# Output projection of a hybrid layer: the second half of its columns computed as seven block products

### Which function is being tuned?

```python
def reference(x, pre_norm_gain, w_in, w_pool, pool_scale, w_out, post_norm_gain):
    # x: (1, 512, 2048) float32; w_out: (2048, 2048)
    hn = _rmsnorm(h, pre_norm_gain[layer])
    proj = jnp.einsum('bsd,de->bse', hn, w_in[layer])
    ...
    y_a = ... * jax.nn.silu(g_a)      # stick-breaking attention, 8 heads x 128
    y_b = ... * jax.nn.silu(g_b)      # multi-scale pool, 4 groups x 256
    mix = jnp.concatenate([y_a, y_b], axis=-1)             # (1, 512, 2048)
    out = jnp.einsum('bse,ed->bsd', mix, w_out[layer])
    h = h + _rmsnorm(out, post_norm_gain[layer])
```

### Which lines change?

Column blocks 0 and 1 stay plain (block 1 now steps through its weights in half chunks of 128x1024, two K tiles each). Blocks 2 and 3 together are computed as seven products, each of 256 tokens, 1024 rows of K and 512 columns: two token tiles, eight K tiles, three matmuls, so 48 matmuls a product. The steps (`LATE`) are 8 plain ones of 24 matmuls and 28 of 12.

- Three sums of blocks of `mix` (operands 1, 2, 3) are formed and split, tile pair by tile pair, from the end of block 0's weight chunks on; operands 0, 4, 5 and 6 are blocks of `mix` as they are.
- Weight sums of products 1 and 4 are formed by an accumulating transfer issued by GpSimd; those of products 2 and 6 by VectorE.
- Partial results are kept, joined and subtracted on ScalarE and VectorE (`kept`, `joined`) between the steps.
- Token tiles 2 and 3 are complete before products 3 and 5 end: ScalarE scales them by rstd, and the residual is added by a transfer that accumulates `x` onto them. Token tiles 0 and 1 come last, with the residual added on VectorE as before.
- The weight halves run through ten slots, with three slots for the high part; some buffers are laid elsewhere for them. The load of the post gain moves behind block 0.

```diff
+PAIRS = KH // 2
+LATE = [("plain", q) for q in range(2 * PAIRS)]
+LATE += [(p, q) for q in range(PAIRS) for p in (0, 1, 2, 6)]
+LATE += [(3, 0)] + [(4, q) for q in range(PAIRS)] + [(3, q) for q in range(1, PAIRS)]
+LATE += [(5, q) for q in range(PAIRS)]
+LATE_STEPS = len(LATE)
+LATE_SLOTS = 10
+TAIL_ROWS = (0, 1)
...
@@ sync @@
-            for j in range(RAW_SLOTS, OUT_HALVES + RAW_SLOTS):
-                sp.wait_ge(o_split, j - RAW_SLOTS + 1)
-                load_half(j)
+            sp.wait_ge(o_chunk_done, KK)
+            sp.dma_start(post_gain_rows[:, :],
+                         post_gain.partition_broadcast(P)).then_inc(rows_gain_loaded, 16)
+            load_late(RAW_SLOTS)
+            load_late(RAW_SLOTS + 1)
+            sp.wait_ge(s_split, 3 * PAIRS)
+            load_late(RAW_SLOTS + 2)
+            for t in range(LATE_SLOTS, LATE_STEPS + 2 * len(TAIL_ROWS)):
+                sp.wait_ge(late_done, t - LATE_SLOTS + 1)
+                load_late(t)
...
@@ scalar @@
+            def late_hi_of(t):
+                kind, q = LATE[t]
+                if kind == 1:
+                    act.wait_ge(late_t1[q], 16)
+                elif kind == 4:
+                    act.wait_ge(late_t3[q], 16)
+                elif kind in (2, 6):
+                    act.wait_ge(late_summed, 2 * q + (2, 6).index(kind) + 1)
+                else:
+                    act.wait_ge(raw_loaded[late_slot(t)], TURN["late", t])
+                if t < HI_SLOTS:
+                    act.wait_ge(step_done, STEPS)
+                    if t == HI_SLOTS - 1:
+                        act.wait_ge(s_split, 3 * PAIRS)
+                else:
+                    act.wait_ge(late_done, t - HI_SLOTS + 1)
+                act.activation(hi_slot(t), late_raw(t), ACT.Copy).then_inc(late_hi_done, 1)
...
+            def rows_scale(s):
+                act.wait_ge(out_rstd_ready, s - 1)
+                for dc, b in ((1, 0), (3, 1)):
+                    act.wait_ge(rows_free, rows_count(s, dc))
+                    part = rows_part(s, b * QUARTER, (b + 1) * QUARTER)
+                    act.activation(part, part, ACT.Copy,
+                                   scale=out_rstd[:, s:s + 1]).then_inc(rows_scaled, 1)
...
@@ vector @@
+            def s_sums(q):
+                ...
+                a11, a21 = mix_pair(q, 0, 0), mix_pair(q, 0, 1)
+                dve.tensor_tensor(sum_pair(o_sum[0]), mix_pair(q, 1, 1), a21,
+                                  ALU.subtract).then_inc(s_summed, 1)
+                dve.wait_ge(s_summed, 3 * q + 1)
+                dve.scalar_tensor_tensor(sum_pair(o_sum[1]), sum_pair(o_sum[0]), -1.0, a11,
+                                         ALU.mult, ALU.subtract).then_inc(s_summed, 1)
+                dve.tensor_tensor(a21, a11, a21, ALU.subtract).then_inc(s_summed, 1)
...
+            for q in range(PAIRS):
+                s_sums(q)
+                s_lo_of(q, 1)
+                s_lo_of(q, 2)
+            for q in range(PAIRS):
+                s4_sums(q)
+                s_lo_of(q, 3)
+                if q < 2:
+                    late_lo_of(q)
...
+            for t in range(LATE_STEPS - 2):
+                if LATE[t + 2][0] == 1:
+                    late_sum(2, LATE[t + 2][1])
+                if LATE[t + 2][0] == 2:
+                    late_sum(6, LATE[t + 2][1])
+                late_lo_of(t + 2)
...
@@ gpsimd @@
+            for q in range(PAIRS):
+                add_late(1, q)
+            for q in range(PAIRS):
+                add_late(4, q)
...
+            for n in range(4):
+                s, a = 2 + n // 2, n % 2 * QUARTER
+                pool.wait_ge(rows_scaled, n + 1)
+                pool.dma_start(rows_part(s, a, a + QUARTER), x[s][:, a:a + QUARTER],
+                               accum_op=ALU.add).then_inc(x_added[n], 16)
...
@@ tensor @@
-            for n in range(2, OUT_CHUNKS - KK):
...
-            for s in range(TT):
-                pe.wait_ge(rows_free, TT + s + 1)
-                for c in range(KK):
-                    if s == 0:
-                        pe.wait_ge(o_split, 2 * (OUT_CHUNKS - KK + c + 1))
-                    mm = rows_tile(3, s, c)
-                mm.then_inc(rows_done, 1)
+            def form_tile(t, i):
+                p, q = LATE[t]
+                for k in range(2):
+                    mm = three(form_bank(p, i), form_operand(p, 2 * q + k, i), late_weights(t, k),
+                               p in (0, 1, 2, 4, 6) and q == 0 and k == 0,
+                               p in (3, 4, 5, 6) and q == PAIRS - 1 and k == 1)
+                return mm
...
+            for t in range(FORM):
+                plain_step(t)
+            for t in range(FORM, LATE_STEPS - 2):
+                form_step(t)
+            t = LATE_STEPS - 2
+            pe.wait_ge(late_split, t + 1)
+            form_tile(t, 0)
+            pe.wait_ge(late_split, t + 2)
+            form_tile(t + 1, 0).then_inc(c11_done, 1)
+            form_tile(t, 1)
+            form_tile(t + 1, 1).then_inc(c11_done, 1)
```

More of the change, by code:

```diff
@@ L70 @@
 MIX_ORDER = (0, 1, 2, 3, 8, 9, 10, 11, 12, 13, 4, 5, 6, 14, 15, 7)
-OUT_HALVES = 2 * OUT_CHUNKS
-ROW_HALVES = 2 * TT
+OUT_HALVES = 2 * KK
 OUT_SLOTS = 4
+PAIRS = KH // 2
[5 more added lines that the diff above has]
+LATE_SLOTS = 10
+LATE_OF = {kind: t for t, kind in enumerate(LATE)}
+FORM = 2 * PAIRS
+TAIL_ROWS = (0, 1)
 QUADRANT = 32
@@ L99, in slot_turns @@
             lands((u, p), ROLE[u][p])
-    for j in range(OUT_HALVES + ROW_HALVES):
+    for j in range(OUT_HALVES):
         lands(("half", j), half_slot(j))
+    for t in range(LATE_STEPS + 2 * len(TAIL_ROWS)):
+        lands(("late", t), late_slot(t))
     return turn
@@ L128, in hybrid_layer @@
             raw_lo = sb("raw_lo", [P, RAW_SLOTS * QUARTER], F32R, heads)
-            post_gain_rows = sb("post_gain_rows", [P, D], scope=heads)
         sb("raw_kept", [P, RAW_SLOTS * QUARTER])
+        with ExitStack() as outs:
+            sb("w_hi_pad", [P, (HI_SLOTS - 1) * QUARTER], scope=outs)
+            o_sum = [sb(f"o_sum{i}", [P, SEQ], scope=outs) for i in range(2)]
         w_hi = sb("w_hi", [P, HI_SLOTS * QUARTER], F32R)
@@ L159, in hybrid_layer @@
             o_lo3 = sb("o_lo3", [P, CHUNK], F32R, outs)
+        with ExitStack() as outs:
+            post_gain_rows = sb("post_gain_rows", [P, D], scope=outs)
+            with ExitStack() as more:
+                raw_more = sb("raw_more", [P, 2 * QUARTER], scope=more)
+            raw_more_lo = sb("raw_more_lo", [P, 2 * QUARTER], F32R, outs)
         with ExitStack() as heads:
@@ L187, in hybrid_layer @@
         mixed_lo = sb("mixed_lo", [P, SEQ], F32R)
+        with ExitStack() as outs:
+            raw_last = sb("raw_last", [P, QUARTER], scope=outs)
+        with ExitStack() as outs:
+            raw_last_lo = sb("raw_last_lo", [P, QUARTER], F32R, outs)
         gate_work = sb("gate_work", [P, SEQ])
@@ L212, in hybrid_layer @@
         w0_loaded = [sem(f"w0_loaded{i}") for i in range(2)]
[L213 removed]
+        raw_loaded = [sem(f"raw_loaded{i}") for i in range(LATE_SLOTS)]
         x_rows_loaded = [sem(f"x_rows_loaded{i}") for i in range(TT)]
@@ L289, in hybrid_layer @@
         final_done = sem("final_done")
+        s_summed = sem("s_summed")
+        s_hi_done = sem("s_hi_done")
+        s_split = sem("s_split")
+        s3_hi_done = sem("s3_hi_done")
+        s3_split = sem("s3_split")
+        late_hi_done = sem("late_hi_done")
+        late_split = sem("late_split")
+        late_done = sem("late_done")
+        late_summed = sem("late_summed")
+        late_t1 = [sem(f"late_t1_{q}") for q in range(PAIRS)]
+        late_t3 = [sem(f"late_t3_{q}") for q in range(PAIRS)]
+        kept = sem("kept")
+        joined = sem("joined")
+        c11_done = sem("c11_done")
+        rows_scaled = sem("rows_scaled")
+        x_added = [sem(f"x_added{i}") for i in range(4)]
         POOL_CONSTS = 4
@@ L304, in final_pieces, with rows_part, rows_tile_of, ss_at @@
         def final_pieces(s):
-            n = FINAL_PIECES if s < TT - 1 else 2 * FINAL_PIECES
+            n = 2 * FINAL_PIECES if s == TAIL_ROWS[-1] else FINAL_PIECES
             return [(i * D // n, (i + 1) * D // n) for i in range(n)]
+        def rows_part(s, a, b):
+            at = (KH + 2 * s) * SEQ + a if a < D // 2 else 2 * s * SEQ + a - D // 2
+            return mix[:, at:at + b - a]
+        def rows_tile_of(s, dc):
+            return rows_part(s, dc * BANK, (dc + 1) * BANK)
+        def ss_at(s, dc):
+            return 4 * s + (0, 1, 3, 2)[dc]
+        FORM_TILES = ((2, 2), (2, 3), (3, 2), (3, 3), (0, 3), (1, 3), (0, 2), (1, 2))
+        def rows_count(s, dc):
+            return TT * dc + s + 1 if dc < 2 else 2 * TT + FORM_TILES.index((s, dc)) + 1
+        def late_raw(t, lo=False):
+            slot = late_slot(t)
+            if slot < RAW_SLOTS:
+                return raw_slot(raw_lo if lo else raw, slot)
+            if slot < RAW_SLOTS + 2:
```

(227 more changed lines are left out.)

170 lines of the change are left out of this document (124 added, 46 removed).

### What did one profiled run look like?

The page is one execution under the profiler, slowest core; times in us unless marked ns, Lnnn a source line. Parts: engine busy times, 40 slices in busy tenths (PEclk is TensorE's granted clock), DMA queues, the critical chain, the costliest instruction groups (busy, mean ns, idle before and its releaser), DMA issues.

```text
span 747.4 us, 9753 instructions
## 1 busy us (share of the span) xinstructions
PE 726.2 (97%) x3792; PEld 618.4 (83%) x3792; DVE 527.9 (71%) x661; ACT 406.0 (54%) x538; POOL 62.8 (8%) x85
## 2 busy tenths in 40 slices
PE   6999989999999999999999999999999999999995
PEld 4778868888888888888888888888877888888884
DVE  3499978888788888788888987897978532133323
ACT  4754566666666656766657666756676232222200
POOL 0000000110020110020110011110000000000000
PEclk9999999999999999999999999999999999999998
DMA  8955445676646666746756656666644613053143
GB/s 288 390 152 129 139 109 146 168 176 171 173 107 178 170 165 182 175 114 169 193 147 169 173 150 170 169 148 163 181 140 172 225 62 138 26 169 102 67 142 112
DMA packets 36237, 118.08 MB, mean 158 GB/s; under 512 B 4064, under 2 KB 5088, under 8 KB 35552
## 3 DMA queue, kind: packets, MB, share of 16 engines
q1 hardware_dynamic: 30288, 96.49, 38.9%
q0 software_dynamic: 5760, 20.97, 16.5%
q10 hardware_dynamic: 144, 0.01, 0.0%
HBM read 113.26 MB, written 4.19 MB: 157 GB/s over the span
## 4 chain that ended last, share of the span: by engine, by line
PE 79%; DVE 9%; ACT 4%; issue 3%; DMA 2%; SPq 1%; POOL 0%; DVEq 0%; POOLq 0%; ACTq 0%
PE ps L1361 33%; PE ps L1363 17%; PE ps L1301 9%; PE ps L1300 9%; PE ps L1299 9%; DMA x_rows<-x 2%; DVE raw_lo L830 2%; DVE mix L867 1%; PE ps L1391 1%; PE ps L1389 1%; ACT w_hi L486 1%; DVE a_ops L899 1%; DVE a_ops L897 1%; DVE a_ops L1082 1%; SPq L381 0%
## 5 line engine op out<-in xcount | busy, mean ns | idle before, releaser
L1361 PE MATMUL ps<-a_ops,w_hi 128*128 128x512 f32 x1120 | 397.9, 399 | 3.6 <-ACT p_neg L584 1.6
L1363 PE MATMUL ps<-a_ops,raw_lo 128*128 128x256 f32 x1120 | 314.2, 281 | 0.0
L1361 PEld LDWEIGHTS ps<-a_ops,w_hi 128*128 128x128 f32 x1120 | 210.5, 188 | 55.8 <-DVE raw_lo L830 2.5
L830 DVE TENSOR_TENSOR raw_lo<-raw,w_hi 128x1024 fp32r<-128x1024 f32 x155 | 188.2, 1219 | 34.7 <-ACT w_hi L486 33.9
L1363 PEld LDWEIGHTS ps<-a_ops,raw_lo 128*128 128x128 f32 x1120 | 211.5, 189 | 0.3
L486 ACT ACTIVATE w_hi<-raw 128x1024 fp32r<-128x1024 f32 x155 | 163.3, 1055 | 66.4 <-PE ps L1363 62.9
L1299 PE MATMUL ps<-a_ops 128*128 128x512 f32 x192 | 75.0, 391 | 1.4 <-DVE a_ops L1082 1.1
L1300 PE MATMUL ps<-a_ops 128*128 128x512 f32 x192 | 74.8, 390 | 0.0
L1301 PE MATMUL ps<-a_ops 128*128 128x512 f32 x192 | 74.7, 389 | 0.0
L1270 POOL DMA_DIRECT2D raw<-w_heads x40 | 34.9, 871 | 308.4 <-DMA raw<-w_heads 308.4
L1090 DVE TENSOR_TENSOR a_ops<-raw,a_ops 128x1024 fp32r<-128x1024 f32 x24 | 28.3, 1219 | 37.8 <-ACT a_ops L682 37.8
(11 more groups left out here) (147 smaller groups left out, 919.5 us busy)
## 6 DMA issues: line engine op xcount, KB each, us to landing
raw<-w_heads SPq DMA_DIRECT2D x100, 512.0 KB, 4.9
raw<-w_heads POOLq DMA_DIRECT2D x40, 512.0 KB, 7.3
raw<-w_out SPq DMA_DIRECT2D x32, 512.0 KB, 4.5
raw<-w_v SPq DMA_DIRECT2D x15, 512.0 KB, 10.1
mix<-xT SPq DMA_DIRECT2D x16, 256.0 KB, 9.9
x_rows<-x SPq DMA_DIRECT2D x4, 1024.0 KB, 12.5
raw<-x SPq DMA_DIRECT2D x8, 512.0 KB, 5.2
out<-mix SPq DMA_DIRECT2D x6, 512.0 KB, 2.7
```

What stands on the lines that cost most here:

```text
L830: dve.tensor_tensor(raw_slot(raw_lo, slot), raw_slot(raw, slot), hi_slot(g).bitcast(F32), ALU.subtract).then_inc(w_split, 1)
L1361: pe.matmul(dst, hi[:, w], a_ops[:, a:a + SEQ], start=k == 0 and p in (0, 1, 5), stop=False, skip_group_check=True)
L1363: mm = pe.matmul(dst[:, HALF:SEQ], lo[:, w], a_ops[:, a:a + HALF], start=False, stop=k == KH - 1, skip_group_check=True)
```

### What were the times without the change?

| | before |
|---|---|
| median time (3 runs, 749.45 to 750.86) | 749.54 us |
| the profiled execution's own time | 749.17 us |
| its span | 747.4 us |
| TensorE matmul busy | 726.2 us, 97% |
| VectorE busy | 527.9 us, 71% |
| ScalarE busy | 406.0 us, 54% |
| GpSimd busy | 62.8 us, 8% |
| mean granted TensorE clock | 0.997 |
| chain that ended last, by engine | PE 79%, DVE 9%, ACT 4%, issue 3%, DMA 2% |

### Faster or slower?

The edit hardly moved the run time (-0.41%).

| | before | after |
|---|---|---|
| median time, timed side by side (7 runs each) | 750.59 us | 747.45 us |
| ratio, 95% interval | | 0.9959 [0.9944, 0.9973] |
| span of the profiled execution | 747.4 us | 745.4 us |
| TensorE matmuls, busy | 3792, 726.2 us | 3744, 714.3 us |
| VectorE busy | 527.9 us | 576.6 us |

The change is faster by 0.41%, 3.1 us, where 6.5 us were forecast, and 747.45 us lies outside the range of 740.8 to 746.8 us. The 48 matmuls are gone and TensorE ends 11.5 us earlier, but the end of the span moved by 2.0 us only.

A forecast was written before the change was run, and what follows sets the result against it. The prediction took the output projection as bound by TensorE. Its terms, -11.1 + 1.5 + 1 + 1.7 = -6.9 us, gave 742.6 us, stated as 743.0 for small waits not counted, range 740.8 to 746.8 us.

The forecast's parts named there:

- The matmuls saved: Output projection, blocks 2 and 3: 384 matmuls fall to 336; the 48 saved, on the path, give 11.1 us less.
- The handover after block 0: After block 0, VectorE's sums and splits need 19 us of 18.5, third weight half 1 us late: 1.5 us back.
- Stalls in the 12-matmul steps: In the form's 2.8 us steps, VectorE's splits, sums and joins are mostly absorbed by three high slots: 1 us back.
- The tail: After the last matmul, tile 0's two final passes hold VectorE, ending some 6.2 us after it, before 4.5: adds 1.7 us.

### Why was the prediction too low, and what the gain was?

**The main cause of the measured 3.1 us is not the seven-product form.** It is that a new one-column tile moved every buffer laid behind it by 32 bytes. The same shift alone, in the kernel before, took 746.34 us against 749.52, a ratio of 0.9961, as the change has (0.9959). And the changed kernel with that tile laid last, the buffers behind it back at their old places, took 750.46 us against 749.75, a ratio of 1.0002 [0.9993, 1.0011]. In the part of the kernel that the change doesn't touch, the distance between pairs of product matmuls goes from 0.353 to 0.350 us: 3 ns on some 1120 pairs, 3.4 us. The prediction looked only at the lines that changed and left the place of the buffers out. That the change came out faster, as forecast, is therefore luck: without the shift it measured no gain.

**What the form saved on TensorE, 8.7 us, went into the end of the kernel.** Forecast was 48 matmuls at 0.231 us, 11.1 us less, and 4.2 us given back: 1.5 at the handover from column block 0 to the new code, 1 for stalls, 1.7 in the tail. Step by step:

- *The matmuls saved.* Right. From the end of block 0 to the last matmul the kernel before took 131.4 us (607.88 to 739.28) and the changed one 122.7 (605.08 to 727.80). That is 8.7 us less, where 11.1 for the matmuls less 2.5 for the handover and the stalls, 8.6, were forecast. That these two add up is luck, as the next two points show.
- *The handover after block 0, put at 1.5 us.* It cost nothing. The forecast let VectorE start when it was free in the kernel before, at 589.5 us; but its last four splits there (584.4 to 589.5 us) were weight halves of block 1, which the change takes out of that place. In the changed kernel it began the sums at 581.65 us and had the first weight half of block 1 split at 599.0, 6 us ahead of its use.
- *Stalls in the 12-matmul steps, put at 1 us.* They came to about 2.5 us, so this error and the one at the handover cancel. TensorE waited three times, each for VectorE's split of a weight half, near the end of the form. At the first and the third, ScalarE summed squares or scaled rows ahead of writing the high part that the split needs; at the second, VectorE itself applied the gain in four passes (714.75 to 717.24 us) ahead of the split. The trace of the changed kernel:

```profile
714.88 0.50 PE L1691 MATMUL ps<-w_hi,a_ops 128*128 128x512 f32 x1 [0.27 <-DVE raw_lo L1471]
718.43 0.50 PE L1691 MATMUL ps<-w_hi,a_ops 128*128 128x512 f32 x1 [0.53 <-DVE raw_lo L1471]
723.77 0.50 PE L1691 MATMUL ps<-w_hi,a_ops 128*128 128x512 f32 x1 [0.94 <-DVE raw_lo L1471]
```

- *The tail, put at 1.7 us more.* This is the step that failed. VectorE's part was right: it ended 6.3 us after the end of the last matmul, forecast 6.2. But the prediction went on that "the transfers that add x to tiles 2 and 3 start before the matmuls end and finish inside the tail", and took the 3.2 us from the last final to the end of the span over from before. Measured: 10.9 us. The transfers were issued from 720.8 us on, the last landed at 736.3, after VectorE had ended at 734.5, and the 2.1 MB of stores for tiles 0 and 1 came behind. The error is 7.7 us. The DMA engines' time was not counted: the additions took 11.7 us of all 16 engines and the ten stores 10.7 us. Put end to end from 722.5 us, when the first addition's data move, these give 744.9 us; the span ended at 745.4.

Put together, in the two traces: TensorE is 2.8 us ahead before the changed part and gains 8.7 us in it, and the stretch from the last matmul's start to the end of the span is 9.5 us longer (17.6 instead of 8.1: 1.8 from VectorE, 7.7 from the stores). That leaves the 2.0 us by which the span is shorter. The medians, 750.59 and 747.45 us, differ by 3.1 us.

**What in the transfers costs.** With the four transfers that add `x` left out, and the residual of two tiles with them, the kernel took 739.49 us, so they cost 8.0 us by the medians and 7.1 by the ratios to before, though the same 4.19 MB of stores left in the last 17 us. With plain transfers of the same size in their place it took 743.55 us: 3 to 4 us are the adding, 4.1 us the moving and waiting. In the changed kernel all DMA engines are busy at 178 to 190 GB/s while the adding transfers run, and at 418 to 420 GB/s with stores alone. The Trainium skill, "DMA: Bandwidth & Descriptors", section "Where 436 GB/s comes from", gives a ceiling of 435 GB/s for the ports; the trace agrees for the stores, at 418 to 420. The same section of the Trainium skill has about 358 GB/s bind between HBM and SBUF; these stores went faster than that, and the measurement decides. The Trainium skill, "DMA: Bandwidth & Descriptors", section "SDMA does more than copy", lists adding two streams as work of a DMA engine; the trace agrees, as no compute engine has a row for this addition other than GpSimd's four issues.

**What it was not.** The queue's order looks guilty, because the stores of tile 0 wait 7.4 us behind those that wait for the additions. With the six stores of tiles 0 and 1 on ScalarE's queue the kernel took 747.11 us, unchanged: each took 8.7 to 10.3 us to land instead of 3.5 to 5.2. Nor is it that all token tiles finish late. With the residual of tiles 2 and 3 added by VectorE, the complete computation took 740.67 us, 6.8 us less than the change (5.6 by the ratios; the longest stall of TensorE, 1.1 us, went with the transfers, and its share is not split off), with the stores just as close together. So the forecast of 743.0 us was near what the form can give once its residual isn't added by transfers. At the old places of the buffers that is not measured; an estimate from 740.67 and the 3.2 us of the shift is about 743.9 us.

What stays open: which of the shifted buffers matters, and by what means. The matrices that the product matmuls read (`a_ops`, `w_hi`, `raw_lo`) lie ahead of the shift, at the same bytes in both kernels. No run moved buffers one by one or by other distances. The Trainium skill, "SBUF — State Buffer", section "Operand start alignment", wants an fp32 operand to start at a multiple of 4 bytes; both places meet that, and they differ by 3.2 us. Half of the transfers' cost (4.1 us) is not split further into bytes, issue on GpSimd and waiting.

### What carries over to other kernels?

When a change adds a small buffer, price its place apart: put the new tile last, or add a dummy of the same size to the old kernel, before the gain is credited to the algorithm. Look up in the built program by how much the buffers behind it moved: here four bytes of tile moved them by 32. For work moved to transfers at the end of a kernel, count the DMA engines' time as one resource with the stores: here 2.1 MB of adding transfers, the first issued 7 us before the last matmul, cost 7 to 8 us, while 5.1 us of the same additions on VectorE, which had idle time there, ended its work 1.1 us later. And a tail term taken over from before holds only if the transfers in it are the same as before.

### What did the runs show of the hardware that was not expected?

- A shift of 32 bytes in SBUF changed the mean distance between pairs of matmuls (512 and 256 columns) from 0.353 to 0.350 us, though no operand of these matmuls moved: 0.353 in both kernels without it (750.59 us before, 750.46 us with the tile last), 0.349 to 0.350 in all six with it (746.34 us for the kernel before with the tile, 747.45 us for the change).
- Four transfers of 512 KB that add into SBUF held all DMA engines busy at 178 to 190 GB/s, less than half of the 418 to 420 GB/s of plain stores, and took a median of 8.2 us and up to 11.5 us to land. Plain transfers of the same rows by the same engine took 7.4 us of all 16 engines instead of 11.7.
- A second queue with work waiting didn't raise the rate: the six stores moved to it took 9.6 us each in the median, and the time stayed the same.
